# A decoder layer on one core: x loaded in strips, early work reordered, low-rank product in fp32r, last columns in pieces

**Profile.** How to read it: one execution, slowest core, us unless ns; L and a number is a source line. 1 busy time by engine, 2 the same in 40 slices (tenths; PEclk the granted TensorE clock), 3 DMA queues, 4 the chain that set the end, 5 groups by cost and what they waited for, 6 DMA issues and landing times.

```text
span 332.0 us, 4702 instructions
## 1 busy us (share of the span) xinstructions
PE 324.1 (98%) x1687; PEld 272.0 (82%) x1687; DVE 222.2 (67%) x318; ACT 182.9 (55%) x258; POOL 23.8 (7%) x33
## 2 busy tenths in 40 slices
PE   6999999999999999999999999999999999999994
PEld 3788888887888889988888888888888888888883
DVE  2788899576885488767547565575465655756853
ACT  3695965578555637645553555355535553645841
POOL 4033540000710000000000000000000000000000
PEclk9999999999999999999999999999999999999999
DMA  7798676743425363765655656657556566560012
GB/s 258 235 393 278 192 246 183 259 134 102 156 84 182 116 182 136 239 197 160 220 196 169 212 190 183 196 157 220 192 177 202 190 191 190 169 204 11 0 44 84
DMA packets 27326, 59.13 MB, mean 178 GB/s; under 512 B 3448, under 2 KB 4528, under 8 KB 27312
## 3 DMA queue, kind: packets, MB, share of 16 engines
q1 hardware_dynamic: 27296, 58.93, 55.2%
q10 hardware_dynamic: 16, 0.00, 0.0%
HBM read 57.88 MB, written 1.05 MB: 178 GB/s over the span
## 4 chain that ended last, share of the span: by engine, by line
PE 96%; DMA 2%; ACT 0%; DVE 0%; SPq 0%; issue 0%; DVEq 0%
PE ps L979 19%; PE ps L983 19%; PE ps L980 19%; PE ps L1247 16%; PE ps L1249 8%; PE ps L1226 4%; PE ps L1001 3%; DMA w_raw<-in_w_in 2%; PE ps L1007 1%; PE ps L1316 1%; PE ps L1315 1%; PE ps L1314 1%; PE ps L1160 1%; PE ps L1084 1%; PE ps L1109 1%; PE ps L1207 1%
## 5 line engine op out<-in xcount | busy, mean ns | idle before, releaser
L863 DVE TENSOR_TENSOR w_lo<-w_raw,w_hi 128x1024 fp32r<-128x1024 f32 x56 | 68.5, 1224 | 57.3 <-ACT w_hi L514 57.1
L514 ACT ACTIVATE w_hi<-w_raw 128x1024 fp32r<-128x1024 f32 x56 | 59.3, 1061 | 75.2 <-PE ps L1249 40.2
L560 DVE TENSOR_TENSOR w_lo<-w_raw,w_hi 128x1024 fp32r<-128x1024 f32 x50 | 62.7, 1264 | 27.6 <-ACT w_hi L305 27.4
L305 ACT ACTIVATE w_hi<-w_raw 128x1024 fp32r<-128x1024 f32 x50 | 52.6, 1058 | 36.1 <-PE ps L983 32.6
L1247 PE MATMUL ps<-act_hl,w_hi 128*128 128x512 f32 x224 | 70.3, 395 | 0.0
L979 PE MATMUL ps<-w_hi,mix_hi 128*128 128x512 f32 x160 | 62.5, 391 | 0.0
L980 PE MATMUL ps<-w_lo,mix_hi 128*128 128x512 f32 x160 | 62.3, 389 | 0.0
L1249 PEld LDWEIGHTS ps<-act_hl,w_lo 128*128 128x128 f32 x224 | 42.1, 188 | 9.9
L983 PE MATMUL ps<-w_hi,mix_lo 128*128 128x512 f32 x160 | 49.9, 389 | 0.0
L1249 PE MATMUL ps<-act_hl,w_lo 128*128 128x256 f32 x224 | 44.0, 278 | 0.0
L979 PE MATMUL ps<-w_hi,act_hl 128*128 128x512 f32 x108 | 43.7, 404 | 0.0
(11 more groups left out here) (223 smaller groups left out, 331.2 us busy)
## 6 DMA issues: line engine op xcount, KB each, us to landing
w_raw<-in_w_up SPq DMA_DIRECT2D x32, 512.0 KB, 4.3
w_raw<-in_w_down SPq DMA_DIRECT2D x32, 512.0 KB, 4.3
w_raw<-in_w_in SPq DMA_DIRECT2D x24, 512.0 KB, 5.5
w_raw<-in_w_out SPq DMA_DIRECT2D x8, 512.0 KB, 3.4
w_raw<-in_w_ple_gate SPq DMA_DIRECT2D x8, 512.0 KB, 4.3
h<-in_x SPq DMA_DIRECT2D x2, 512.0 KB, 3.7
w_raw<-in_w_ple_proj SPq DMA_DIRECT2D x2, 512.0 KB, 4.3
out<-z SPq DMA_DIRECT2D x3, 256.0 KB, 2.0
```

What stands on the lines that cost most here:

```text
L305: nc.scalar.activation(w_hi[:, v % PAIRS, :], w_raw[:, v % RAW, :], ACT.Copy).then_inc(hi_done, 1)
L514: nc.scalar.activation(w_hi[:, v % PAIRS, :], w_raw[:, v % RAW, :], ACT.Copy).then_inc(hi_done, 1)
L560: nc.vector.tensor_tensor(w_lo[:, v % PAIRS, :], w_raw[:, v % RAW, :], w_hi[:, v % PAIRS, :].bitcast(F32), ALU.subtract).then_inc(lo_done, 1)
L863: nc.vector.tensor_tensor(w_lo[:, v % PAIRS, :], w_raw[:, v % RAW, :], w_hi[:, v % PAIRS, :].bitcast(F32), ALU.subtract).then_inc(lo_done, 1)
```

**Timings so far.**

| what | value |
|---|---|
| median of 3 runs | 333.48 us (333.31 to 334.06) |
| the profiled execution's own time | 333.71 us |
| its span in the trace | 332.0 us |
| PE busy | 324.1 us (98%) |
| DVE busy | 222.2 us (67%) |
| ACT busy | 182.9 us (55%) |
| HBM read | 57.88 MB, mean 178 GB/s |
| granted TensorE clock | 0.9 or more of full speed in all 40 slices |

**Reference program.**

```python
u = rms_norm(h, g_mix)                     # h = x, 256 x 1024 float32
z = u @ w_in                               # 1024 x 3088: GLA q,k,v,gate,low-rank; MoBA q,k,v
gq, gk, gv, gg, ga, mq, mk, mv = split(z)
log_a = log_sigmoid(ga @ w_gla_a2 + b_gla_a) / 16     # low-rank: 16 -> 256 columns
o_gla = rms_norm(gla_chunked(gq, gk, gv, log_a), g_gla_out) * silu(gg)
q = rope(rms_norm(mq, g_moba_q), positions)           # 4 heads of 128
k = rope(rms_norm(mk, g_moba_k), positions)
h = h + concat(o_gla, attention(q, k, mv)) @ w_out
h = h + square(relu(rms_norm(h, g_ffn) @ w_up)) @ w_down          # 1024 -> 4096 -> 1024
gate = sigmoid(rms_norm(h, g_ple_gate) @ w_ple_gate)
h = h + gate * rms_norm(p @ w_ple_proj, g_ple_emb)
```

**Patch.**

- x is loaded in four strips of 256 columns instead of two tiles of 128 rows, interleaved on the queue with the first group of w_in. The first two 128-row blocks of that group come as DMAs of their own, and all its rows bring the 16 low-rank columns along (528 columns instead of 512); the separate load of those columns is gone. The small loads go behind the first group, or to ScalarE's queue.
- The 9 matmuls on zeros become 3, 2 and 3, placed around the transposes of the gains and of the first strip. The first half's matmuls are issued by row block in a new order, each with its own wait. Strips 1 to 3 are transposed between the halves.
- Positions come as rows and are transposed on TensorE; the rotation angles are worked out on VectorE between the splits of the first group, the two Sin on ScalarE there too.
- The row factor, the copy-out of the first group, the squares and rotation of q and k stand earlier in the engines' programs. Factors of q and k share one Ln, one Exp and one Newton step; a Newton step has three instructions instead of four.
- The low-rank product takes fp32r operands: 96 rows (high and low parts side by side) instead of 32 rows in float32.
- The last 512 gate columns are computed as three pieces (512, 256, 256 columns), each in its own PSUM bank and each copied out, multiplied and added by itself.

```diff
 DK, DV = 64, 128
 CHUNK = 64
 LOWRANK = 16
+GA_ROWS = 6 * LOWRANK
 TAU = 16.0
 EPS = 1e-6
-WARM_UP = 9
+WARM_UP = (3, 2, 3)
+STRIP = 256
+STRIPS = D // STRIP
 HALF = 1024
 RAW, PAIRS = 8, 4
+G0_COLS = LOWRANK + NW
 C_GQK, C_GV, C_GG, C_GA, C_MQ, C_MK, C_MV = 0, 512, 1024, 1536, 1552, 2064, 2576
 GROUP_COLS = [C_MQ, C_MK, C_GQK, C_GG, C_GV, C_MV]
...
 
 T_BANK = [4, 4, 0]
+
+
+def strip_place(i, kt):
+    return (2, 0) if (i, kt) == (0, 1) else (T_BANK[i] + kt // 2, kt % 2)
...
+        def raw_half(v):
+            return raw_g0[:, 2 * v:2 * v + 2, LOWRANK:G0_COLS] if v < H_GROUP[1] else raw_slot(v, 2)
...
-                    sp.wait_ge(lo_done, v - RAW + 1)
+                    sp.wait_ge(lo_done, max(v - RAW + 1, H_GROUP[1]))
                 nc.sync.dma_start(raw_slot(v, src.shape[1]), src).then_inc(raw_ready[v % RAW], 16)
...
+            def load_strip(b):
+                c = slice(b * STRIP, (b + 1) * STRIP)
+                nc.sync.dma_start(h[:, :, c], x[:, c].rearrange("(t p) n -> p t n", p=P)).then_inc(x_in[b], 16)
+
+            load_strip(0)
+            def first_group(k0, kn):
+                return w_in[k0 * P:(k0 + kn) * P, C_GA:C_GA + G0_COLS].rearrange("(k p) n -> p k n", p=P)
+
+            nc.sync.dma_start(raw_g0[:, 0:1, :], first_group(0, 1)).then_inc(first_raw, 16)
+            nc.sync.dma_start(raw_g0[:, 1:2, :], first_group(1, 1)).then_inc(raw_ready[0], 16)
+            for b in range(1, STRIPS):
+                load_strip(b)
+                nc.sync.dma_start(raw_g0[:, 2 * b:2 * b + 2, :], first_group(2 * b, 2)).then_inc(raw_ready[b], 16)
+            nc.sync.dma_start(a2_raw[:, :], w_a2.unsqueeze(0).broadcast_to([6, LOWRANK, 256])).then_inc(a2_in, 16)
...
+            for j in range(1, 4):
+                load(H_GROUP[1] + j, cols_half(w_in, 2 * j, GROUP_COLS[1]))
...
 
-                act.wait_ge(x_T, 4 * i + b + 1)
+                if (i, b) == (0, 0):
+                    act.wait_ge(first_x_T, 1)
+                else:
+                    act.wait_ge(x_T, 4 * i + b + 1)
                 for k in range(2):
+                    if (i, b, k) == (0, 0, 1):
+                        act.wait_ge(x_T, 1)
                     c = KT * i + 2 * b + k
-                    last = nc.scalar.activation(act_hi[:, 2 * b + k, :], ps[:, T_BANK[i] + b, k * SEQ:(k + 1) * SEQ], ACT.Copy,
+                    bank, m = strip_place(i, 2 * b + k)
+                    last = nc.scalar.activation(act_hi[:, 2 * b + k, :], ps[:, bank, m * SEQ:(m + 1) * SEQ], ACT.Copy,
                                                 scale=gains[:, c:c + 1])
+                    if (i, b, k) == (0, 0, 0):
+                        last.then_inc(first_act_hi, 1)
...
             act.wait_ge(gains_ready, 1)
             high_transposed(0, 0)
-            split(0)
+            act.wait_ge(raw_ready[0], 16)
+            nc.scalar.activation(w_hi[:, 0, NW:], raw_half(0)[:, 1, :], ACT.Copy).then_inc(hi_done, 1)
             high_transposed(0, 1)
             split(1)
             high_transposed(0, 2)
-            high_transposed(0, 3)
...
-            act.wait_ge(p_T, 1)
-            nc.scalar.activation(p_hi[:, :, :], ps[:, 2, :].rearrange("p (k s) -> p k s", k=2), ACT.Copy).then_inc(p_hi_ready, 1)
-            split(4)
             act.wait_ge(trig_arg, 1)
             nc.scalar.activation(sin_t[:, :], angle[:, :], ACT.Sin).then_inc(trig_ready, 1)
             nc.scalar.activation(cos_t[:, :], turns[:, :], ACT.Sin).then_inc(trig_ready, 1)
             nc.scalar.preload_act_table_set("natural_log_exp_and_others")
+            high_transposed(0, 3)
+            act.wait_ge(first_raw, 16)
+            act.wait_ge(raw_ready[3], 16)
+            act.wait_ge(ga_zeros, 1)
+            nc.scalar.activation(ga_copies[:, :, :, 0, :], w_ga_3, ACT.Copy).then_inc(ga_hi_ready, 1)
+            split(3)
+            act.wait_ge(a2_in, 16)
+            nc.scalar.activation(a2[:, :], a2_raw[:, :], ACT.Copy).then_inc(a2_rounded, 1)
+            for t in range(T):
+                nc.scalar.activation(scratch[:, t * D:(t + 1) * D], h[:, t, :], ACT.Square,
+                                     accum_out=ss[:, t:t + 1]).then_inc(ss_ready, 1)
+            split(4)
+            act.wait_ge(ga_done, 1)
+            nc.scalar.activation(ga_T[:, :], ps[0:GA_ROWS, 4, 0:SEQ], ACT.Copy).then_inc(ga_rounded, 1)
             act.wait_ge(ms_ready, 1)
             rough_rsqrt(rs[:, 0:T], ms[:, 0:T], rough_ready)
+            act.wait_ge(p_T, 1)
+            nc.scalar.activation(p_hi[:, :, :], ps[:, 6, :].rearrange("p (k s) -> p k s", k=2), ACT.Copy).then_inc(p_hi_ready, 1)
...
             nc.scalar.activation(la_nabs[:, :, :], la_nabs[:, :, :], ACT.Ln, bias=one[:, 0:1]).then_inc(log1p_ready, 1)
+            split(7)
             act.wait_ge(la_ready, 1)
             nc.scalar.activation(la_hi[:, :, :], la[:, :, :], ACT.Copy).then_inc(la_hi_ready, 1)
-            split(7)
-            group_out(0)
-            split(8)
             act.wait_ge(z_ready, 1)
             nc.scalar.activation(squares, z[:, Z_MQ, :, :].rearrange("p t n -> p (t n)"), ACT.Square).then_inc(sq_ready, 1)
+            split(8)
             split(9)
+            group_out(1)
+            act.wait_ge(z_ready, 2)
+            act.wait_ge(msq_ready, 1)
+            nc.scalar.activation(squares, z[:, Z_MK, :, :].rearrange("p t n -> p (t n)"), ACT.Square).then_inc(sq_ready, 1)
...
-            act.wait_ge(msq_ready, 1)
-            rough_rsqrt(rs_q[:, :], ss_q[:, :], rough_qk)
             split(10)
+            act.wait_ge(msq_ready, 2)
+            rough_rsqrt(rs_qk[:, :], ss_qk[:, :], rough_qk)
             split(11)
-            group_out(1)
-            act.wait_ge(z_ready, 2)
-            act.wait_ge(msq_ready, 1)
-            nc.scalar.activation(squares, z[:, Z_MK, :, :].rearrange("p t n -> p (t n)"), ACT.Square).then_inc(sq_ready, 1)
...
-            for n, t, c0, c1 in GATE_PIECES:
+            for i, (n, t, c0, c1) in enumerate(GATE_PIECES):
                 if n == 1:
-                    act.wait_ge(tile_done, t + 1)
-                nc.scalar.activation(gate_tmp[:, n, t, c0:c1], ps[:, 4 + 2 * n + t, c0:c1], ACT.Sigmoid,
+                    act.wait_ge(piece_done, i - 1)
+                nc.scalar.activation(gate_tmp[:, n, t, c0:c1], ps[:, GATE_BANKS[i], c0:c1], ACT.Sigmoid,
                                      scale=rs[:, 4 + t:5 + t]).then_inc(gate_done, 1)
...
             def refine(y, m, tmp):
 
                 link(nc.vector.tensor_tensor(tmp, y, y, ALU.mult))
-                link(nc.vector.tensor_tensor(tmp, tmp, m, ALU.mult))
-                link(nc.vector.tensor_scalar(tmp, tmp, -0.5, 1.5, ALU.mult, ALU.add))
-                return nc.vector.tensor_tensor(y, y, tmp, ALU.mult)
+                link(nc.vector.scalar_tensor_tensor(tmp, tmp, -0.5, m, ALU.mult, ALU.mult))
+                return nc.vector.scalar_tensor_tensor(y, tmp, 1.5, y, ALU.add, ALU.mult)
...
+            dve.wait_ge(pos_in, 16)
+            nc.vector.tensor_copy(pos_rows[:, :], pos_i[:, :]).then_inc(pos_rows_ready, 1)
...
+            dve.wait_ge(first_raw, 16)
+            nc.vector.tensor_copy(w_hi[:, 0, 0:NW], raw_half(0)[:, 0, :]).then_inc(first_w_hi, 1)
+            dve.wait_ge(first_act_hi, 1)
+            first_low(0).then_inc(first_act_lo, 1)
+            dve.wait_ge(first_w_hi, 1)
+            nc.vector.tensor_tensor(w_lo[:, 0, 0:NW], raw_half(0)[:, 0, :], w_hi[:, 0, 0:NW].bitcast(F32),
+                                    ALU.subtract).then_inc(first_w_lo, 1)
+            dve.wait_ge(act_hi_ready, 1)
+            first_low(1).then_inc(act_lo_ready, 1)
+            dve.wait_ge(hi_done, 1)
+            nc.vector.tensor_tensor(w_lo[:, 0, NW:], raw_half(0)[:, 1, :], w_hi[:, 0, NW:].bitcast(F32),
+                                    ALU.subtract).then_inc(lo_done, 1)
+
+            dve.wait_ge(pos_T, 1)
+            dve.wait_ge(inv_in, 16)
+            link(nc.vector.tensor_copy(pos_f[:, :], ps[:, 3, KT:KT + T]))
+            for t in range(T):
+                last = nc.vector.tensor_scalar(angle[:, t * 64:(t + 1) * 64], inv_b[:, :], pos_f[:, t:t + 1], None, ALU.mult)
+            link(last)
+            link(nc.vector.tensor_scalar(turns[:, :], angle[:, :], 1.0 / TWO_PI, ROUND, ALU.mult, ALU.add))
             low_transposed(0, 1)
+            link(nc.vector.tensor_scalar(turns[:, :], turns[:, :], -ROUND, None, ALU.add))
+            for part in (PI_A, PI_B, PI_C):
+                link(nc.vector.scalar_tensor_tensor(angle[:, :], turns[:, :], -part, angle[:, :], ALU.mult, ALU.add))
             split(1)
+            link(nc.vector.tensor_scalar(angle[:, :], angle[:, :], PI_BELOW, -PI_BELOW, ALU.min, ALU.max))
+            link(nc.vector.scalar_tensor_tensor(turns[:, :], angle[:, :], -1.0, angle[:, :], ALU.mult, ALU.min))
+            nc.vector.tensor_scalar(turns[:, :], turns[:, :], HALF_PI, None, ALU.add).then_inc(trig_arg, 1)
             low_transposed(0, 2)
             split(2)
```

(139 more changed lines are left out.)

156 lines of the change are left out of this document (62 added, 94 removed).

**Estimate beforehand.** The prediction took TensorE to bound the kernel, without a visible wait from 9.01 to about 327.5 us. Gains of 1.0 + 0.8 + 0.6 = 2.4 us gave 331.1 us, range 329.6 to 332.9 us.

**Effect.** The edit hardly moved the run time (+0.17%).

The changed kernel takes 334.29 us (median of 22 runs, 333.38 to 335.51) against 333.68 us (median of 22 runs, 333.20 to 334.06) before: ratio 1.0017, 95% interval 1.0009 to 1.0024. It is slower by about 0.6 us, where 2.4 us less was forecast. The profiled execution took 334.07 us, its span is 332.3 us (332.0 before).

The account below looks back on a forecast made before the run.

Parts of the forecast that it names:

- the start: Before the first real matmul at 9.01 us: first product 3.2 us earlier, less transposes and waits, net gain 1.0 us.
- the low-rank product: On TensorE, 1.13 us before: in fp32r two overlapping matmuls of 256 columns, about 0.3 us, gain 0.8 us.
- the end: Behind the last gate tile at about 327.5 us: one 256-column piece last saves about 0.7, less 0.1, gain 0.6 us.
- moving the angles, norms and rotations: On VectorE, with the merged Newton step: worth nothing by itself, but keeps VectorE ahead of a TensorE that comes sooner.
- The 13 transposes: Between the halves at the start: 12 transposes at 0.12 us each come back, costing 1.4 us.
- The 0.8 us set down for waits: At the start: early matmul pairs wait for fresh splits, and first products may run at 0.39 us each; 0.8 us together.
- The other side: VectorE falls behind in the first group, TensorE waits some 2 us, first products at 0.39: about 334.5 us; slower 0.08.

**Why the prediction was wrong.**

It forecast 331.1 us, 2.4 us less, from three terms: 1.0 us at the start, 0.8 for the low-rank product, 0.6 at the end. Measured were 334.29 us, 0.6 us more. In what follows, w_in comes in halves of 128 x 1024 elements, counted from 0, and the keys' transposes lie behind half 13. In the two profiled executions the start costs 0.24 us more, the low-rank product gives 1.0, a transposition of gains that moved behind half 7 costs 0.36, waits for VectorE cost 1.34 and the end gives 0.6: together 0.3 us more, as the spans say (332.3 against 332.0 us).

**The main cause: GpSimd's rotation, moved onto VectorE's chain.** The prediction said that TensorE waits for none of VectorE's work in the kernel before, so that moving the angles, norms and rotations is worth nothing by itself and only keeps VectorE ahead; it set nothing down for it. That TensorE did not wait was true; that VectorE would stay ahead is the step that failed. The change copies out the first group earlier, so GpSimd multiplies the queries from 27.3 to 31.2 us instead of from 33.2 us, and the keys up to 42.8 us. In that stretch VectorE has hardly a pause (busy 17.77 of 18 us between 26 and 44, against 15.75 before), and its instructions that read two tensors from SBUF grew beside GpSimd's, from 1.22 to 1.73 us and from 0.69 to 1.65 us. The low parts of the weights came late, and TensorE waited for half 7, where it lost 0.74 us, and 0.17 us at half 12. In the kernel before such encounters lie later and cost nothing: two splits beside GpSimd took 3.46 us and TensorE waited for neither. With GpSimd's rotation cut to 1 of 64 columns and all else as changed, these instructions took 1.22 and 0.69 us, the stretch from half 3 to the keys' transposes fell from 34.74 to 33.42 us, and the kernel took 0.9954 of before (0.9941 to 0.9968) instead of 1.0017 (1.0009 to 1.0024). The ratios lie 0.6% or 2.1 us apart, the traces show 1.3 us of that in this stretch; where the rest comes from is not shown. The same cut of GpSimd's work in a second order of the kernel, with the queries' rotation late and the key work behind halves 11 and 12, took the ratio from 1.0000 to 0.9965.

The Trainium skill, "SBUF — State Buffer", section "Who interferes with whom", says that an instruction of VectorE with two SBUF inputs contends with one of GpSimd that reads SBUF, and calls the pair of ports that the two share an exclusive lock. The traces agree: a split took up to 2.32 us beside GpSimd and 1.21 to 1.22 alone, and a reduction, which the section says never contends on this chip, took 1.21 us both ways. They also show the other direction: where a split started 0.01 us ahead of a GpSimd multiplication it kept its 1.21 us, and the multiplication took 2.36 us instead of 1.29.

**It needs both engines.** With GpSimd's rotation whole (the queries' held back until half 7 was split) but VectorE's angle and rotation work nearly left out, no wait was left either and the ratio was 0.9942. Holding GpSimd's queries back alone removed the wait at half 7, but 0.51 and 0.19 us of it came back at halves 11 and 12, where the change puts the key work first, and the ratio was 1.0004. Putting half 7 back behind the cumulated decays (1.0039) or the angle work back behind the first group's splits (1.0059) made it slower. Their traces fit one reading, which is argued and not shown by a run of its own: VectorE has so little slack there that whatever brings TensorE sooner or VectorE later ends in a wait.

**The start, forecast 1.0 us faster, came out 0.24 us slower.** The first product was forecast 3.2 us sooner and started 2.7 us sooner (6.31 against 9.01 us). The second strip of x landed at 8.04 us, behind two blocks of weights on the queue, so TensorE idled 0.62 us after its first four matmuls. The 13 transposes that now lie between the halves, which the forecast had priced but for one, cost some 1.4 us. What it had left out is the angle work on VectorE and ScalarE beside the first group: with it moved behind the group, the way from the second strip's transposes to half 3 fell from 12.22 to 11.27 us. The 0.8 us set down for waits was too little; the strip and the angles alone make 1.6 us.

**The low-rank product, forecast 0.8 us, gives about 1.0 us of TensorE's time, but not for nothing.** The product fell from 1.13 to 0.40 us, and the matmuls at its sides run closer. In the changed kernel 0.36 us of that go for the transposition that moved in behind half 7, and 0.68 are left where nothing waits. The product's extra splits lie on VectorE, too: put alone with the new tail into the kernel before, it made TensorE wait 0.85 us for the split of the next half in the profiled execution, and the median of the two together was 0.9986 instead of the 0.996 that was expected of them.

**The end, forecast 0.6 us, came out at 0.4 to 0.6.** From the keys' transposes to the end the changed kernel needs 277.25 us against 277.85 before, narrower matmuls included. The kernel before with only the new end and the new low-rank product needs 277.42, so up to 0.2 us may come from other parts of the change.

**The other side was named rightly, and given too small a chance.** The prediction's way to a slower kernel was VectorE falling behind, at 334.5 us; that is what happened, at 334.29 us. Its reason was half right: the angles did cost the first group some 0.95 us, but they were not what made the later waits, as the time rose when they were put back. It did not name GpSimd. And the first four products took 1.17 us, 0.29 each and not 0.39.

**What to carry to other kernels.**

When the second engine is busy for 27 of 29 us, "the first one never waits for it" says only that the slack was not negative. Ask of a move of work how much slack is left at each hand-over behind it, and which engines come to run side by side. GpSimd's work can become part of VectorE's time where VectorE reads two tensors from SBUF beside it: here a GpSimd instruction of 1.3 us lengthened single VectorE instructions by up to 1.1 us. A gain on TensorE that is paid with splits on VectorE has to be booked on both.

**What the runs showed of the hardware.**

An instruction that takes one of its two tensors from PSUM kept its length beside GpSimd: 0.68 us from 29.94 us on in the changed kernel, inside GpSimd's multiplication from 29.42 to 31.18 us, between two stretched ones of 1.65 and 1.73 us.

A very small instruction can be held up too: a VectorE instruction on 128x8 elements took 1.27 us beside GpSimd's rotation, with the queries held back, and 0.17 us elsewhere:

```profile
32.75 1.27 DVE L603 TENSOR_SCALAR ss_qk<-ss_qk 128x8 f32<-128x8 f32 x1
```

The clock fell after one early start. In the profiled execution of the changed kernel with GpSimd's rotation cut to 1 of 64 columns TensorE waited 1.54 us for the second strip of x, and then the granted clock fell to 0.50, the 1.2 GHz level, from about 9.7 to 13 us. Busy times by stretch (us, then PE, PEld, DVE, ACT, POOL busy with counts, granted clock, DMA share, GB/s):

```profile
8.00:9.00 1.00, 0.33 (x3) 0.33 (x4) 0.39 (x1) 0.57 (x1) 0.00 (x0) 1.00 1.06 394
9.00:10.00 1.00, 1.00 (x7) 0.72 (x5) 0.75 (x4) 0.63 (x2) 0.00 (x0) 0.83 1.06 405
10.00:13.00 3.00, 3.00 (x10) 2.22 (x9) 2.79 (x9) 1.15 (x2) 0.00 (x0) 0.50 1.07 370
```

Its eight matmuls there ran at 0.42 us each instead of 0.23, some 1.5 us in all, and that execution took 334.18 us against a median of 332.82. That and the late strip are why half 3 starts at 21.74 us there instead of 20.31. With VectorE's angle and rotation work nearly left out TensorE waited 1.82 us at the same place and the clock stayed at full speed, so the wait alone doesn't decide it.

The mean granted clock of the other executions says more. With the angles put back the three slowest executions (336.34 to 337.35 us) had 0.995 and all others 0.998 or more; with the queries late and the key work back the slowest (335.63 us) had 0.988. But the spread of the changed kernel (333.38 to 335.51 us) does not come from there: its seven slowest executions, from 334.61 us on, all had 1.000. Its cause is open.
